# Prompt attention: the first key head split by ScalarE and VectorE, masks ahead of the value parts

## The diff under test

In the block of prompt attention, in both layers: the parts of key head 0 are no longer made by GpSimd. ScalarE, behind its table load, copies the head to the high part of both partition halves, and VectorE subtracts for both low parts, ahead of its two casts of constants; TensorE waits for a semaphore of its own for this head, and the count for later key heads is lowered by one. GpSimd begins with the queries. In every head of groups A and B GpSimd now writes the two masks ahead of the value parts.

```diff
+        d_first_hi, d_first = S("d_first_keys_high"), S("d_first_keys_low")
@@ gpsimd
-                        if first_of[m] == hn:
+                        if first_of[m] == hn and m > 0:
...
                         own.did(pool.tensor_tensor(q_st[s][64 - a:128 - a, :], q, hi.bitcast(F32), ALU.subtract), d_qb)
+                        if g != "c":
+                            w = span[g] * P
+                            pool.wait_ge(d_bias[s], 16 * (hn // 2 + 1))
+                            own.did(pool.memset(bias_h[s][0:64, w - 64:w], MASKED), d_mask)
+                            own.did(pool.memset(bias_h[s][64:P, 0:64], MASKED), d_mask)
                         if first_of[m] == hn:
                             v = v_tok[:, 0:NPT, vc:vc + HD]
...
-                        if g != "c":
-                            w = span[g] * P
-                            pool.wait_ge(d_bias[s], 16 * (hn // 2 + 1))
-                            own.did(pool.memset(bias_h[s][0:64, w - 64:w], MASKED), d_mask)
-                            own.did(pool.memset(bias_h[s][64:P, 0:64], MASKED), d_mask)
@@ tensor, scores
-                            pe.wait_ge(d_kb, m + 1)
+                            pe.wait_ge(*((d_kb, m) if m else (d_first, 2)))
@@ scalar
                     load_tables(act)
+                    first = heads[0]
+                    a0 = 64 * first[3]
+                    for a in (a0, 64 - a0):
+                        act.activation(ks_hi[0][a:a + 64, :], qk[a0:a0 + 64, Q_TILES + first[4], 0:SEQ], ACT.Copy)\
+                            .then_inc(d_first_hi, 1)
                     act.activation(q_smp[:], qk[:, 0:Q_TILES, SEQ:T], ACT.Copy)
@@ vector
                     own = Own(dve, d_dve)
+                    first = heads[0]
+                    a0 = 64 * first[3]
+                    for i, a in enumerate((a0, 64 - a0)):
+                        dve.wait_ge(d_first_hi, i + 1)
+                        dve.tensor_tensor(ks_lo[0][a:a + 64, :], qk[a0:a0 + 64, Q_TILES + first[4], 0:SEQ],
+                                          ks_hi[0][a0:a0 + 64, :].bitcast(F32), ALU.subtract).then_inc(d_first, 1)
                     dve.tensor_copy(ident_r[:], ident[:]).then_inc(d_rounded, 1)
                     dve.tensor_copy(causal_r[:], causal[:]).then_inc(d_rounded, 1)
```

## What the kernel has to compute

```python
# A: 6 query heads on 2 key heads, own chunk of 64 + 2 past chunks, bias by distance, sink
# B: 5 heads, own chunk + 8 past chunks, learned bias
# C: 5 heads, causal, with logit[t,s] += sum of log forget values between s and t
s = einsum("bqhd,bshd->bhqs", q, k) * d ** -0.5 + bias      # masked outside the band
p = softmax(s, axis=-1)
o = einsum("bhqs,bshd->bqhd", p, v)
```

## The kernel as it stood

| what | value |
|---|---|
| median of 3 runs | 3451.3 us (3449.65 to 3466.47) |
| profiled execution, its own time | 3448.5 us |
| its span | 3446.7 us |
| mean granted TensorE clock | 0.914 of full |
| TensorE matmul busy | 2922.6 us (85%) |
| VectorE busy | 1679.7 us (49%) |
| GpSimd busy | 1254.7 us (36%) |
| ScalarE busy | 774.2 us (22%) |
| bias loads (10 from the forget sums), issue to landing | 3.8 us median |

### One profiled run, no edit

The page is one execution under the profiler, slowest core; times in us unless marked ns, Lnnn a source line. Parts: engine busy times, 40 slices in busy tenths (PEclk is TensorE's granted clock), DMA queues, the critical chain, the costliest instruction groups (busy, mean ns, idle before and its releaser), DMA issues. The chain is left out here.

```text
span 3446.7 us, 48399 instructions
## 1 busy us (share of the span) xinstructions
PE 2922.6 (85%) x19074; PEld 2796.9 (81%) x19074; DVE 1679.7 (49%) x3625; ACT 774.2 (22%) x1515; POOL 1254.7 (36%) x589
## 2 busy tenths in 40 slices
PE   2989799668389999999919997987686999999994
PEld 2989689358289999999919996974575999999993
DVE  8520687348843333333466107864566333333336
ACT  1210566231220000000121106653214100000002
POOL 2122695101334344434231217841123443344431
PEclk9999999579589999999959999997886999999997
DMA  4341111325211111111023301122340111111101
GB/s 187 120 136 45 26 47 36 122 80 191 104 49 37 49 49 49 37 49 49 13 92 129 128 26 33 49 70 82 132 142 25 50 48 37 49 49 48 37 25 63
DMA packets 115055, 240.09 MB, mean 70 GB/s; under 512 B 42308, under 2 KB 78696, under 8 KB 102676
## 3 DMA queue, kind: packets, MB, share of 16 engines
q1 hardware_dynamic: 114900, 238.02, 20.1%
HBM read 211.94 MB, written 33.80 MB: 71 GB/s over the span
## 5 line engine op out<-in xcount | busy, mean ns | idle before, releaser
L362 PE MATMUL psum<-u_lo,w_hi 128*128 128x352 f32 x2304 | 744.2, 323 | 0.0
L362 PE MATMUL psum<-u_hi,w_hi 128*128 128x352 f32 x2304 | 742.8, 322 | 1.0 <-ACT v_rows L864 0.6
L362 PE MATMUL psum<-u_hi,w_lo 128*128 128x352 f32 x2304 | 743.2, 323 | 0.0
L340 POOL CAST w_hi<-w_raw 128x2048 fp32r<-128x2048 f32 (+1 forms) x92 | 177.6, 1931 | 1264.1 <-DVEq L1742 357.2
L1745 DVE SCALAR_TENSOR_TENSOR acc_t<-psum,mods,acc_t 128x704 f32<-128x704 f32 (+2 forms) x768 | 401.2, 577 | 293.4 <-PE psum L362 293.4
L362 PE MATMUL psum<-h_hi,w_lo 128*128 128x352 f32 x1536 | 495.3, 322 | 0.0
L362 PE MATMUL psum<-h_lo,w_hi 128*128 128x352 f32 x1536 | 495.0, 322 | 0.0
L362 PE MATMUL psum<-h_hi,w_hi 128*128 128x352 f32 x1536 | 494.3, 322 | 0.0
L342 POOL TENSOR_TENSOR w_lo<-w_raw,w_hi 128x2048 fp32r<-128x2048 f32 (+1 forms) x92 | 457.4, 4971 | 7.4
L362 PEld LDWEIGHTS psum<-u_hi,w_hi 128*128 128x128 f32 x2304 | 433.0, 188 | 2.3 <-issue 2.0
L362 PEld LDWEIGHTS psum<-u_lo,w_hi 128*128 128x128 f32 x2304 | 433.2, 188 | 0.0
(11 more groups left out here) (211 smaller groups left out, 4848.6 us busy)
## 6 DMA issues: line engine op xcount, KB each, us to landing
w_raw<-in_w_all SPq DMA_DIRECT2D x86, 1024.0 KB, 4.8
w_ada_f<-in_w_ada_t SPq DMA_DIRECT2D x48, 512.0 KB, 3.3
w_ada_b<-in_w_ada_t SPq DMA_DIRECT2D x32, 512.0 KB, 3.3
scr_o<-o_head SPq DMA_DIRECT2D x32, 256.0 KB, 2.6
row_tiles<-scr_o SPq DMA_DIRECT2D x16, 512.0 KB, 7.1
w_raw<-in_w_v SPq DMA_DIRECT2D x6, 1032.0 KB, 12.8
w_ada_a<-in_w_ada_t SPq DMA_DIRECT2D x10, 512.0 KB, 17.9
bias<-scr_forget_new SPq DMA_DIRECT2D x10, 512.0 KB, 3.8
```

What stands on the lines that cost most here:

```text
L340: pool.tensor_copy(w_hi[s][:, 0:c], raw[s][:, 0:c]).then_inc(pool_step, 1)
L362: mm = pe.matmul(out[:, b, :], w[s][:, c:c + P], a[:, k, b * NB:(b + 1) * NB], start=(k == 0 and w is w_hi and a is a_hi), stop=(k == n - ...
```

## Timing with the edit

The edit hardly moved the run time (-0.3%).

| what | before | with the change |
|---|---|---|
| median of 20 runs each | 3453.53 us (3448.32 to 3471.68) | 3444.88 us (3430.19 to 3459.71) |
| ratio, 95% interval | | 0.997 (0.9956 to 0.9984) |
| profiled execution, its own time | 3448.5 us | 3441.48 us |
| its span | 3446.7 us | 3439.6 us |
| mean granted TensorE clock | 0.914 | 0.915 |

The kernel is faster by 0.3%: 0.003 of 3453.5 us is 10.4 us (5.5 to 15.2 by the interval), while the two medians lie 8.7 us apart. The forecast was 10.6 us.

What follows compares the result with a forecast made beforehand. TensorE was taken to bound the kernel but to stand still at prompt attention's start. 5.8 us per layer less 0.5 for disturbance gave 5.3, 10.6 for two layers: 3451.3 - 10.6 = 3440.7 us, range 3434 to 3448.

Steps and rivals of the forecast that it cites:

- What bounds the start: Start of prompt attention: GpSimd builds keys and queries alone; VectorE's first logits wait for its second mask until 376.13 us.
- The key chain is the longer one: Attention start: ScalarE's copies and VectorE's subtractions end near 368.9 us, after GpSimd's queries (366.6) and masks (367.5).
- VectorE's two subtractions: Low parts of key head 0, at 1.75 us each by a 1056-column operation, ending near 367.2 and 368.9 us.
- The disturbance between VectorE and GpSimd: Attention start: the two engines disturbing each other, 0.5 us taken off the 5.8 us per layer.
- The saving per layer: Earlier first logits in each layer's attention: 5.8 us less 0.5, so 5.3 us, 10.6 for two layers.
- The gain is carried on whole: After the attention start: later heads keep their order but for the masks, and a barrier carries the gain on.
- The rival: At 12 later key heads GpSimd's bias wait delays each attend 1.9 us: 3463.5 us; no chance of its own given.

## Looking back

### Why the prediction was right in its sum, and which terms were mis-sized

The forecast was 3440.7 us, 10.6 us below a median before of 3451.3. Over 20 runs each, the change gave a ratio of 0.997, which is 10.4 us, and a median of 3444.88 us within the range of 3434 to 3448; the median before was itself 3453.5 us over those runs. The direction and the mechanism held, and two terms of the sum were mis-sized in ways that nearly cancelled. That the sum came out within 0.2 us of the ratio is luck: the interval of the ratio reaches from 5.5 to 15.2 us, the two medians lie 8.7 us apart, and the earlier start of the first logits accounts for 9.3 us in two layers.

- **What bounds the start** (GpSimd preparing keys, queries and masks alone while TensorE and VectorE wait): held. This is the main cause of the gain: the first logits started 13.05 us after the start of each attention block before and 8.38 us after it with the change, and the blocks shrank from 241.7 and 241.4 us to 236.0 and 235.9. With the first keys moved to ScalarE and VectorE and the masks left behind the value parts, the first logits started at 8.44 us, the blocks took 236.5 and 236.1 us and the ratio was 0.9962.
- **The key chain is the longer one** (ScalarE's table load and two copies, then VectorE's two subtractions, against GpSimd's queries and masks): held. It was forecast to end at 5.8 us after the block's start, before the casts, and ended at 6.1. ScalarE's two copies took 2.13 us together where at most 2.1 were allowed. The queries ended at 3.5 us, as forecast, the masks at 3.9 (forecast 4.4), and the value parts at 7.1, ahead of the first attend at 11.5.
- **VectorE's two subtractions**, sized at 1.75 us each from a 1056-column operation of another stage: mis-sized. With GpSimd out of the way, in the kernel whose start was delayed by twenty copies, both took 2.47 us together. In the change they took 3.71 us, near the 3.5 of the forecast, but because they shared their time with GpSimd. The 1.75 us was a mean of 64 operations that already held such waits. The timeline of the kernel before shows 1.26 us with GpSimd idle, and 2.01 us when the operation began during a GpSimd cast:

```profile
1240.28 1.26 DVE L1732 TENSOR_TENSOR h_relu<-h_relu 128x1056 f32<-128x1056 f32 x1 [10.94 <-ACT h_relu L1722]
...
1250.89 1.89 POOL L340 CAST w_hi<-w_raw 128x2048 fp32r<-128x2048 f32 x1 [5.69 <-ACTq L1721]
1251.88 2.01 DVE L1732 TENSOR_TENSOR h_relu<-h_relu 128x1056 f32<-128x1056 f32 x1 [10.35 <-ACT h_relu L1722]
```

- **The disturbance between VectorE and GpSimd**, taken as 0.5 us: mis-sized. It was 1.24 us on the subtractions and 0.86 us on the first constant cast (1.09 against 0.23), 2.1 us in all. From the end of the subtractions to the first scores, with the two casts between them, the forecast allowed 0.5 us and the trace showed 1.32. The timeline of the kernel before already had the long cast, beside a GpSimd cast that ran from 363.09 to 364.12:

```profile
363.11 1.09 DVE L1155 CAST ident_r<-ident 128x128 fp32r<-128x128 f32 x1 [35.98 <-PEq L728]
```

Subtractions and disturbance together were put at 3.5 + 0.5 = 4.0 us where 2.47 + 2.1 = 4.6 were measured, and this is the difference between the two savings below. Putting the casts ahead of the subtractions brought the first logits forward by 1.24 us, to 7.14, and confirmed that they stood at the chain's end.
- **The saving per layer**, 5.3 us: at the first logits it was 4.7, and in the blocks 5.75 and 5.43. Block length less the first logits' start was 228.7 and 228.3 us before and 227.6 in both layers with the change. Over all eight traces, experiments included, it lies between 227.6 and 229.2 us, and the four blocks with the longest are the four with the most TensorE busy time: the two of before with 212.77 and 212.67 us, and two others, one of them of the whole change traced again, with 213.11 and 214.12. The changed kernel's first trace had 211.63 and 211.58. So about one microsecond per layer of the measured shortening is most likely scatter in how long TensorE's instructions took, and not something the change did; that is read off the rows and was not tested.
- **The gain is carried on whole**: held. A start delayed by a further 19.64 us lengthened the blocks by 20.06 and 20.17 us and the kernel by about 43 us for two layers, read from the median of five runs.
- **The rival** (GpSimd waiting for the bias ahead of the value parts at 12 later key heads, six in each layer, 3463 us): did not happen. With the masks back behind the value parts and the keys left as in the change, the blocks were 0.5 and 0.2 us longer, not shorter. The masks moved alone brought the first logits to 11.68 us and shortened both blocks together by 2.7 and 4.0 us in two traces. The total times of that kernel, a ratio of 0.9969 in one comparison and 0.9987 (0.9967 to 1.0006) in the other, scatter too much to weigh it.

What the total times cannot show: the sample attention behind the second block took 108.3 us before, 119.1 with the change and 123.1 with the keys alone, at granted clocks of 0.72, 0.63 and 0.60, with the same instructions in each. Why the clock differs from execution to execution there stays open.

### What to carry to other kernels

Behind a barrier, lay out the preparation chain of every engine from the block's first instant and see which one the first product waits for: spreading it over idle engines here brought the first logits 4.7 us forward, and the block kept all of it; a start delayed by a further 19.6 us was passed on in full as well. Put work that depends on nothing (constants, here) ahead of the chain's first wait and not behind its last step, and count float32 subtractions and casts of VectorE and GpSimd that run at the same time as taking turns. Before a mean duration from another stage goes into a sum, look at its single rows: 1.75 us here was a mixture of 1.26 and of longer ones beside GpSimd. Where executions scatter by 10 us, judge an effect of 1 to 5 us by the length of the stage that it changes, in several traces.

### What the runs showed of the hardware

VectorE and GpSimd took turns. In the changed kernel GpSimd's cast and subtraction of the value parts took 1.09 and 2.04 us beside VectorE's subtractions, against 0.61 and 1.18 us when VectorE was idle; VectorE's cast of 128x128 showed 1.09 us and ended at 369.44, just behind GpSimd's subtraction (369.36), against 0.23 us with GpSimd silent. GpSimd's subtraction of the queries, which was running when VectorE's began, was not lengthened (2.34 us, and 2.35 with VectorE silent). The 0.15 us memsets, which fell within VectorE's subtractions, were not lengthened either, and ScalarE's copies took 1.07 us each whether GpSimd was at work or not.

The Trainium skill, page "SBUF — State Buffer", section "SBUF: two separate sides", says that VectorE and GpSimd share one pair of ports to SBUF, the core's working memory, under an exclusive lock: a GpSimd operation, or a VectorE operation that has two inputs there or runs in a two-port mode, takes it for its whole length if it starts first, and the other waits; a VectorE operation with two inputs there contends only with a GpSimd operation that reads SBUF. The trace agrees. VectorE's subtractions began 1.08 us before GpSimd's subtraction of the queries ended and took 1.24 us longer; GpSimd's subtraction of the value parts began 1.00 us before VectorE's ended and took 0.86 us longer; VectorE's cast began 1.01 us before that one ended and took 0.86 us longer. The memsets read nothing and were not delayed. Whether the cast ran in a two-port mode is not shown.

A good part of the scatter between executions goes with TensorE's clock. Of the 20 runs of the changed kernel the fastest, 3430.2 us, had a mean granted clock of 0.917 and the slowest, 3459.7 us, one of 0.909, and over all 20 time and clock are correlated at -0.92. In the stage of sample attention the granted clock lay between 0.60 and 0.72, that is a mixture of 1.2 and 2.4 GHz, and the stage took 107.6 to 123.4 us over eight traces with the same work; TensorE's busy time in it went from 75.8 to 91.8 us between those two.
